# Hybrid decoder layer on 8 cores: side jobs one chunk later, and the first gate pair as third beat

## The chip, the cores and the metric

The kernel runs on the 8 cores of one Trainium2 chip, as one program with each core's own part of the sequence. The metric is the device time in microseconds of the slowest core. The engines are TensorE (PE in the profile), VectorE (DVE), ScalarE (ACT), GpSimd (POOL) and SyncE (SP), whose queue here issues every DMA.

## The reference

One layer of a decoder block over x [1, 2048, 1024] and a memory [1, 256, 1024], all float32:

```python
h = rms_norm(x, norm_g); proj = h @ w_in
u_ssm, z_ssm, q, k, v, z_attn, q_mem, z_mem, gate_logits = split(proj)
y = gelu(s5_ssm(u_ssm, ...)); y = y * sigmoid(y @ w_glu + b_glu); o_ssm = y * silu(z_ssm)
# 12 heads of 64 in 3 groups: windows 128, 512, 2048 with dilations 1, 4, 16, relative bias,
# the groups weighed against each other by their softmax sums
o_attn = dilated_attention(q, k, v, rel_bias) * silu(z_attn)
o_mem = softmax(q_mem @ k_mem.T * 128**-0.5) @ v_mem * silu(z_mem)   # 4 heads of 128
gates = sigmoid(gate_logits + b_gate)                                # 3 x 1024 columns
merged = gates[0]*(o_ssm@w_br_ssm) + gates[1]*(o_attn@w_br_attn) + gates[2]*(o_mem@w_br_mem)
return rms_norm(x + merged @ w_out, final_norm_g)
```

## The kernel before

**Work split.** Core n owns 256 tokens. There is no traffic between cores: each computes what it needs of the tokens before its own. Every product of float32 operands is made from a high part (a copy rounded to fp32r, by ACT) and a low part (the difference, by DVE or POOL), as three matmuls (`three_pass`). One unit of such work is 24 matmuls of 128 x 128 by 256 columns.

**Stage 1, the chunks.** The sequence up to the own tokens is 8 chunks of 256 tokens (`NCORES = 8`). For chunk c, PE makes 8 passes: slots 0 to 5 are u passes (inputs of the state space branch), slots 6 and 7 value passes (320 columns: values and scores of the third attention group). Chunk 0 has a prologue of its own with the own queries (`qt` passes). u passes are kept by DVE (`keep_pass`, into ev), value passes by ACT. Passes use four PSUM banks in turn, so pass p waits for the keep of pass p-4. `SLOTS` lists (chunk, slot). Each engine has its own in-order program that walks the same slots: keep the pass before, the steps of jobs (`job_slots`), the scores of the chunk, then `table_slot`.

**Jobs.** A job prepares one block of tokens: j < 8 are the chunks, 8 is the own tokens (NCORES), 9 and 10 the tokens before them that windows reach, 11 the memory (JOB_MEM). Its steps are a load of xt (the tokens by row), `sq` and `root` (ACT), `recip` (DVE), `spread` (two small PE matmuls that turn the scales into a row), `keep` (ACT, rinv), and the load of x with `split` (high and low part). For side jobs 8 to 11 the rows are first scaled (`scale`, 8 DVE instructions). There is one buffer xt, so a load of it waits for the square before. Side jobs 8 and 9 run in chunk 7, jobs 10 and 11 in the first beats (`JOB_BEATS`). `h_ready` counts split jobs.

**Tables.** The state space tables are made in 8 units of 6 groups, each over 6 slots from slot `S_TAB` on. In steps w of a unit: w0 DVE `output_rows`; w1 DVE `transposable`; w2 DVE `angles`; w3 PE the k matmuls, ACT sines, exponentials and copies of rot; w4 PE transposes, ACT kpad copies, DVE `rotations`; w5 ACT m3 copies, DVE `response`. SP stores ca at w2, rot at w5 and, at w0 of the next unit, m3 and toep (8 DMAs).

**Stage 2, the beats.** `BEATS` lists pairs of weight columns, each of 2 to 6 units: q, k0, v0, k1, v1, qm, km, vm, zm, za, zs, gate, glu, gate, br, out. A pair's weights (1 MB) are loaded by SP into one of two w_raw buffers (`load_pair(i)` waits until pair i-2 is split), split by ACT (`high`) and by DVE, or by POOL for the beats in `POOL_AT`. `N_STAY` = 6 is the pair of beat 0. w_raw lies over bpar/sx (buffer 0) and cpar/ss (buffer 1) of the tables. Between the units stand: `chunk_inputs(v)`, 12 pieces of the chunk sums (beats `V_AT`; loads `load_v`), the bias tables (`load_mirrored`, `bias_turn`, `bias_table`, at beats 1 to 6), attention (`A_AT` scores, `B_AT` turns, `C_AT` `attend`), the fold and the three thirds of the scan (`FOLD_AT`, `R_AT`, `X_AT`, `Y_AT`; `load_third`, `load_outputs` for ca3 and toep3), memory attention and the merge. The third attention group reads v2b (`load_wide_values`, 1 MB each).

**Order of SP at the end of stage 1.** In chunk 7, slot 3, it waits for the last k matmuls and rotations and loads pairs 6 and 7; then m3 and toep of the last unit, pair 8, x of job 10, `store_chunk(7)`, `load_mirrored(0)`, and beat by beat pair b+9, mirrored(b+1), and at beat 1 v(0) and v(1).

## Time and profile before

| | us |
|---|---|
| median of 2 timed runs | 762.26 |
| lowest and highest | 758.74, 765.77 |
| the profiled execution | 751.21 |
| its span, first to last instruction of the slowest core | 749.4 |
| PE busy | 678.5 (91%) |
| DVE busy | 441.0 (59%) |
| ACT busy | 391.2 (52%) |
| DMA queue's packets, share of 16 engines | 66.5% |

The spans of the eight cores lie between 737.6 and 749.4 us. The span runs from the first instruction to the last. The stretches of the slowest core: prologue to 69.3 us, chunks 1 to 7 to 261.5, beats to about 660, merge and output to the end. Matmuls are pipelined, so PE's busy time is not PE at its peak. The granted clock of PE is 1.2 or 2.4 GHz; in the profile's rows 0.5 or 1.0, or a mean.

### The profile page before, as it was taken

Reading aid. Unit: us, or ns where it says so; the run is one execution under the profiler, and the core shown is the slowest. Engines: PE = TensorE matmul, PEld = TensorE weight load, DVE = VectorE, ACT = ScalarE, POOL = GpSimd, SP = SyncE. Lnnn points to the kernel's source line nnn. Section 1 sums busy time; section 2 is a strip of 40 time slices with the busy share of each in tenths; the row PEclk is TensorE's granted clock in tenths of the full one; section 3 lists DMA queues with packets and bytes.
Section 4 is the critical chain, followed back from the end, with each engine's and each line's share of the span. In section 5 each row is a group of like instructions: output and inputs, shape, how many; then the busy total and the mean of one; then the engine's idle time right before and its main releaser. Section 6 shows DMA issues by size and latency. Waiting matters only on the chain.

```text
span 749.4 us, 12580 instructions; the slowest of 8 cores (737.6 to 749.4 us)
## 1 busy us (share of the span) xinstructions
PE 678.5 (91%) x5080; PEld 649.0 (87%) x5080; DVE 441.0 (59%) x776; ACT 391.2 (52%) x739; POOL 54.2 (7%) x19
## 2 busy tenths in 40 slices
PE   7988998999999958939799999999799998979995
PEld 7958998999999958939688998899799997979995
DVE  4685957785877363373469643554132446887764
ACT  5767366776687644322245554534123588353453
POOL 1000000000000002221124440000000000000000
PEclk9998999999999979969999999988588999999998
DMA  8899756888868998940845538674764643478741
GB/s 239 280 288 278 227 158 149 220 234 235 213 181 211 286 291 226 270 125 1 236 140 188 182 113 244 182 220 112 213 154 128 180 157 128 145 236 279 245 178 56
DMA packets 123029, 146.64 MB, mean 196 GB/s; under 512 B 35351, under 2 KB 107963, under 8 KB 113244
## 3 DMA queue, kind: packets, MB, share of 16 engines
q1 hardware_dynamic: 122972, 145.85, 66.5%
q8 instruction: 40, 0.66, 0.3%
q14 instruction: 17, 0.14, 0.1%
HBM read 115.10 MB, written 30.73 MB: 195 GB/s over the span
## 4 chain that ended last, share of the span: by engine, by line
PE 42%; DVE 22%; ACT 14%; DMA 9%; issue 7%; SPq 5%; DVEq 0%; ACTq 0%
PE bank L1895 10%; PE bank L1896 10%; PE bank L1897 10%; ACT rgh L854 3%; PE bank L2152 2%; DMA gate_d<-gst 2%; PE bank L2151 2%; DVE tmp L1305 2%; PE bank L2117 2%; DVE rgl L1335 2%; DMA w_raw<-w_all 2%; DMA toep<-toep_d 2%; ACT sm L961 1%; SPq L623 1%; DVE v_t L1648 1%
## 5 line engine op out<-in xcount | busy, mean ns | idle before, releaser
L1335 DVE TENSOR_TENSOR rgl<-w_raw,rgh 128x2048 fp32r<-128x2048 f32 (+1 forms) x36 | 80.9, 2247 | 95.5 <-ACT rgh L854 95.4
L1895 PE MATMUL bank<-hoh,rgh 128*128 128x256 f32 x416 | 128.0, 308 | 1.6 <-DVE rgl L1335 1.4
L1896 PE MATMUL bank<-hol,rgh 128*128 128x256 f32 x416 | 121.9, 293 | 0.0
L1897 PE MATMUL bank<-hoh,rgl 128*128 128x256 f32 x416 | 121.5, 292 | 0.0
L1895 PE MATMUL bank<-h1h,w1h 128*128 128x256 f32 x384 | 111.2, 290 | 5.6 <-DVE w1l L1320 3.6
L854 ACT ACTIVATE rgh<-w_raw 128x2048 fp32r<-128x2048 f32 (+1 forms) x47 | 88.4, 1881 | 41.3 <-PE bank L1897 29.4
L1896 PE MATMUL bank<-h1l,w1h 128*128 128x256 f32 x384 | 109.3, 285 | 0.0
L1897 PE MATMUL bank<-h1h,w1l 128*128 128x256 f32 x384 | 109.2, 284 | 0.0
L1895 PEld LDWEIGHTS bank<-hoh,rgh 128*128 128x128 f32 x416 | 84.6, 203 | 4.9 <-issue 2.6
L1896 PEld LDWEIGHTS bank<-hol,rgh 128*128 128x128 f32 x416 | 84.3, 203 | 2.3 <-issue 2.0
L1897 PEld LDWEIGHTS bank<-hoh,rgl 128*128 128x128 f32 x416 | 84.1, 202 | 0.0
L1895 PEld LDWEIGHTS bank<-h1h,w1h 128*128 128x128 f32 x384 | 74.2, 193 | 7.4 <-DVE h1l L1351 3.8
L830 POOL TENSOR_TENSOR rgl<-w_raw,rgh 128x2048 fp32r<-128x2048 f32 x11 | 50.8, 4614 | 341.2 <-ACT rgh L854 341.2
L1897 PEld LDWEIGHTS bank<-h1h,w1l 128*128 128x128 f32 x384 | 74.3, 193 | 0.0
L1896 PEld LDWEIGHTS bank<-h1l,w1h 128*128 128x128 f32 x384 | 74.2, 193 | 0.0
L1648 DVE TENSOR_TENSOR v_t<-bank,v_w 128x224 f32<-128x224 f32 x96 | 32.7, 382 | 54.4 <-ACT uown L1107 54.4
L1895 PE MATMUL bank<-wvh,h1h 128*128 128x320 f32 x128 | 41.4, 324 | 5.4 <-DVE wvl L1392 4.1
L1896 PE MATMUL bank<-wvl,h1h 128*128 128x320 f32 x128 | 40.6, 317 | 0.0
L1897 PE MATMUL bank<-wvh,h1l 128*128 128x320 f32 x128 | 40.5, 317 | 0.0
L1895 PE MATMUL bank<-oh,rgh 128*128 128x256 f32 x128 | 37.1, 290 | 3.2 <-issue 2.8
L1897 PE MATMUL bank<-oh,rgl 128*128 128x256 f32 x128 | 36.9, 288 | 0.0
L1896 PE MATMUL bank<-ol,rgh 128*128 128x256 f32 x128 | 36.9, 288 | 0.0
(357 smaller groups left out, 1613.1 us busy)
## 6 DMA issues: line engine op xcount, KB each, us to landing
w_raw<-w_all SPq DMA_DIRECT2D x50, 1024.0 KB, 6.9
xb<-x_all SPq DMA_DIRECT2D x13, 1024.0 KB, 7.9
xt<-x_tok SPq DMA_DIRECT2D x12, 1024.0 KB, 8.3
u_d<-ev SPq DMA_DIRECT2D x16, 384.0 KB, 8.5
v_u<-u_d SPq DMA_DIRECT2D x48, 128.0 KB
q_d<-stage SPq DMA_DIRECT2D x8, 512.0 KB, 4.9
qraw<-q_d SPq DMA_DIRECT2D x7, 512.0 KB, 9.5
ca_d<-ca SPq DMA_DIRECT2D x8, 384.0 KB, 6.7
```

The costliest lines, as they stand in the source:

```text
L623: sp.dma_start(v2_d[2 * c:2 * c + 2].rearrange("r p c -> p r c"), ev[:, c % 2, at:at + 4 * P].rearrange("p (r c) -> p r c", r=2)).then_inc ...
L830: nc.gpsimd.tensor_tensor(lo, w_raw[:, i % 2, :, 0:kt, :], hi.bitcast(F32), ALU.subtract).then_inc(w_lo_pool, 1)
L854: nc.scalar.activation(pair_parts(i)[0][:, :, 0:kt, :], w_raw[:, i % 2, :, 0:kt, :], ACT.Copy).then_inc(w_hi, 1)
L1305: link(nc.vector.tensor_tensor(out, a, b, op))
L1335: nc.vector.tensor_tensor(lo, w_raw[:, i % 2, :, 0:kt, :], hi.bitcast(F32), ALU.subtract).then_inc(w_lo, 1)
L1648: ins = nc.vector.tensor_tensor(v_t[:, e, 2 * g:2 * g + 2, :, :], val[:, 2 * g:2 * g + 2, :, :], w[:, g, :, :].unsqueeze(2).to_broadcast(( ...
L1895: nc.tensor.matmul(out, ah, bh, start=(start and n == 0), stop=False)
L1896: nc.tensor.matmul(out, ah, bl, start=False, stop=False)
L1897: mm = nc.tensor.matmul(out, al, bh, start=False, stop=(stop and n == len(pairs) - 1))
L2117: mm = nc.tensor.matmul(psum[3 + a][:, NC * e:NC * (e + 1)], v_m3[:, i, g, :], v_u[:, i, g, :], start=True, stop=True)
L2151: nc.tensor.matmul(out, ca3[:, g, :], xs[:, TG * o + g, :], start=True, stop=False)
L2152: mm = nc.tensor.matmul(out, toep3[:, g, :], uown[:, TG * o + g, :], start=False, stop=True)
```

## The change

- **Side jobs.** They no longer run in chunk 7 and the first beats. `SIDE_JOB` squares job 8, 9, 10, 11 in slot 6 of chunks 2, 3, 4, 5; root, recip and spread follow in slots 3, 5, 7 of the next chunk, keep in slot 0 of the one after. `NORMS` is the order of xt loads, and counts of semaphores go by `norm_at`. Their scales have buffers of their own (`r_side`, `rinv_side`) and the second half of bank 4. `split` is now two steps, `high` on ACT in slot 1 and `low` on DVE in slot 2. Job 8 is scaled in chunk 6, slot 6 and split in chunk 7, slots 2 and 3; job 9 in chunk 7, slots 4, 6, 7; job 10 at beats 0 and 1; job 11 at beats 3 and 7.
- **Prologue.** Job 1's split comes after the `qt` loop, and the pieces of P_V in steps 1 to 4.
- **Tables.** `S_TAB` 12 to 13; ACT's sines move to w4, behind the kpad copies; `rotations` to w5, behind `response`; SP stores rot at w0 of the next unit. `scores_low` is in slot 3.
- **Stores and loads.** `store_chunk` becomes `store_inputs` (slot 0) and `store_values` (slot 1) with semaphores of their own. x is loaded in slot 3 for chunk c+3. v_w has two DMAs and its own semaphore that DVE waits for, and DVE's product of v_t is one instruction instead of two.
- **Order after chunk 7.** Pair 6 and x of job 10 in slot 4; rot, m3 and toep of the last unit, then pair 7 in slot 5; then store_inputs(7), pair 8, v(0), store_values(7), mirrored(0), v(1), and then the beats.
- **Beats.** Gate pair 0 becomes beat 2, k0 to zs come one later (with their weights in `w_all`), the other gates keep their index. `V_AT`, `A_AT`, `B_AT`, `C_AT` and `POOL_AT` move by one; `FOLD_AT`, `R_AT`, `X_AT`, `Y_AT` and what follows stay. `load_wide_values(1)` is at beat 18 instead of 17, `load_outputs(1)` stays at 18.

The diff, cut to its core:

```diff
-BEATS = ([("q", g) for g in range(2)] + [("k0", 0), ("v0", 0), ("k1", 0), ("v1", 0)]
+BEATS = ([("q", g) for g in range(2)] + [("gate", 0)] + [("k0", 0), ("v0", 0), ("k1", 0), ("v1", 0)]
          + [("qm", i) for i in range(2)] + [("km", i) for i in range(2)] + [("vm", i) for i in range(2)]
          + [("zm", i) for i in range(2)] + [("za", i) for i in range(3)] + [("zs", i) for i in range(3)]
-         + [("gate", i) for i in range(GATES_FIRST)] + [("glu", i) for i in range(3)]
+         + [("gate", i) for i in range(1, GATES_FIRST)] + [("glu", i) for i in range(3)]
...
-V_AT = (2, 3, 4, 4, 5, 5, 5, 6, 7, 8, 9, 10)
-A_AT = (5, 7, 9, 11)
-A2_AT = {14: 4, 17: 5}
-B_AT = (6, 8, 10, 12, 15, 18)
-C_AT = (7, 9, 11, 13, 16, 19)
+V_AT = (1, 2, 3, 4, 5, 6, 6, 7, 8, 9, 10, 11)
+A_AT = (6, 8, 10, 12)
+A2_AT = {15: 4, 18: 5}
+B_AT = (7, 9, 11, 13, 16, 19)
+C_AT = (8, 10, 12, 14, 17, 20)
...
-POOL_AT = tuple(range(1, 12))
+POOL_AT = tuple(range(2, 13))
...
-    SPREAD_BANK = [4] * (NCORES + 1) + [5] * 3
-    S_TAB, PER = 12, 6
-    ALL_TAB = (6, 8, 9, 10, 11)
+    S_TAB, PER = 13, 6
+    ALL_TAB = (6, 9, 10, 11, 12)
+    SIDE_JOB = {2: NCORES, 3: NCORES + 1, 4: NCORES + 2, 5: NCORES + 3}
+    NORMS = [0, 1, 2, 3] + [j for c in range(3, 7) for j in (SIDE_JOB[c - 1], c + 1)]
...
+        if chunk == 0:
+            return {6: [("root", 1), ("recip", 1)], 7: [("spread", 1)]}.get(slot, [])
+        if chunk == NCORES - 1:
+            return {0: [("keep", NORMS[-2]), ("keep", chunk)], 2: [("high", NCORES)], 3: [("low", NCORES)],
+                    4: [("scale", NCORES + 1)], 6: [("high", NCORES + 1)], 7: [("low", NCORES + 1)]}.get(slot, [])
+        at = {0: [("keep", chunk)], 1: [("high", chunk + 1)], 2: [("sq", chunk + 1), ("low", chunk + 1)],
+              3: [("root", chunk + 1)], 5: [("recip", chunk + 1)], 7: [("spread", chunk + 1)]}
+        if chunk in SIDE_JOB:
+            at[6] = [("sq", SIDE_JOB[chunk])]
+        if chunk - 1 in SIDE_JOB:
+            side = SIDE_JOB[chunk - 1]
+            for slot_, what in ((3, "root"), (5, "recip"), (7, "spread")):
+                at[slot_].insert(0, (what, side))
+        if chunk - 2 in SIDE_JOB:
+            at[0].insert(0, ("keep", SIDE_JOB[chunk - 2]))
+        if chunk == NCORES - 2:
+            at[6] = [("scale", NCORES)]
+        return at.get(slot, [])
...
+    JOB_BEATS = {0: [("scale", NCORES + 2)], 1: [("high", NCORES + 2), ("low", NCORES + 2)], 3: [("scale", JOB_MEM)],
+                 7: [("high", JOB_MEM), ("low", JOB_MEM)]}
...
-                if 0 <= u < NU and w == 5:
-                    keep_rotations(u)
                 if 1 <= u <= NU and w == 0:
                     u -= 1
+                    keep_rotations(u)
                     keep_inputs(u)
                     keep_responses(u)
...
-                if i == 0 or s == KS:
-                    load_x(c + 2)
+                if s in (KS, N_P1 - 1):
+                    load_x(2 + (s == N_P1 - 1))
+                if i == 3 and c < NCORES - 1:
+                    load_x(c + 3)
                 if s == N_P1 - 1:
                     load_tokens(2)
                     load_queries(1)
+                if i == 0 and c:
+                    store_inputs(c - 1)
                 if i == 1 and c:
-                    store_chunk(c - 1)
+                    store_values(c - 1)
                 table_slot(s)
-                if i == 3 and c < NCORES - 1:
+                if i == 3 and c < NCORES - 2:
+                    load_tokens(SIDE_JOB[c] if c in SIDE_JOB else c + 2)
+                if i == 4 and c < NCORES - 1:
+                    load_queries(c + 1)
+                if i == 7 and c in SIDE_JOB:
                     load_tokens(c + 2)
-                    load_queries(c + 1)
-                if i == 2 and c == NCORES - 1:
-                    load_tokens(NCORES + 1)
-                if i == 5 and c == NCORES - 1:
-                    load_tokens(NCORES + 2)
-                if c == NCORES - 1 and i == 3:
+                if c == NCORES - 1 and i == 4:
 
                     sp.wait_ge(k_mm, NU)
                     sp.wait_ge(ba_ready, NU)
+                    sp.wait_ge(ang_done, N_ANG * (NU - 1) + 2)
+                    load_pair(N_STAY)
+                    load_x(NCORES + 2)
+                if c == NCORES - 1 and i == 5:
+
+                    sp.wait_ge(ca_ready, NU)
                     sp.wait_ge(rot_ready, NU)
-                    load_pair(N_STAY)
                     load_pair(N_STAY + 1)
+            store_inputs(NCORES - 1)
             load_pair(N_STAY + 2)
...
-            load_x(NCORES + 2)
-            store_chunk(NCORES - 1)
...
-                        sp.wait_ge(ev_stored[e], 64 * NCORES // 2)
+                        sp.wait_ge(u_stored[e], 32 * NCORES // 2)
+                    sp.wait_ge(v_stored[0], 32 * NCORES // 2)
+                    sp.wait_ge(m3_kept, 16 * NU)
+                    sp.wait_ge(rot_kept, 16 * NU)
...
+            load_v(0)
+            store_values(NCORES - 1)
             load_mirrored(0)
+            load_v(1)
...
-                if b == 1:
-                    load_v(0)
-                    load_v(1)
                 for v in chunks_at(b):
                     if v < NV - 2:
                         load_v(v + 2)
-                if b == 1:
-                    load_tokens(JOB_MEM)
-                if b == 4:
+                if b == 2:
                     load_x(JOB_MEM)
...
-                if b == 12:
+                if b == 13:
                     load_wide_scores()
                     load_wide_values(0)
                 if b == 15:
                     load_outputs(0)
-                if b == 17:
+                if b == 18:
...
-                if what == "split":
+                    act.wait_ge(x_spread, norm_at(j) + 1 + (j >= NCORES))
+                    if 2 <= j < NCORES:
+                        act.wait_ge(p1_cols, kept_count(pass_at(j - 2, KS - 1)))
+                    if j == NCORES:
+                        act.wait_ge(bias_kept, 16)
+                    nc.scalar.activation(rinv_of(j), spread_of(j), ACT.Copy).then_inc(x_kept, 1)
+                if what == "high":
...
-                if w == 3:
+                if w == 4:
...
+                        nc.scalar.activation(kpad[:, g, (CH - 1) * HG:],
+                                             psum[7][32 * (g % 4):32 * (g % 4) + HG, P * (g // 4):P * (g // 4 + 1)],
+                                             ACT.Copy).then_inc(k_out, 1)
+                if w == 4:
...
-                if k == 0:
-                    job_step("split", 1)
-                if k == 2:
+                if k == 1:
                     act.wait_ge(w_loaded[P_V % 2], 16 * (P_V // 2 + 1))
-                if k >= 2:
-                    for e in range(4 * (k - 2) // 3, 4 * (k - 1) // 3):
-                        high_piece(P_V, e)
+                if 1 <= k <= KD // 2:
+                    for e in range(2):
+                        high_piece(P_V, 2 * (k - 1) + e)
             first_scores_high(KD - 1)
+            job_step("high", 1)
...
-                if c and i == 2:
+                if c and i == 3:
...
+                dve.wait_ge(vw_loaded[v % 2], 32 * (v // 2 + 1))
+                if v == 0:
+                    dve.wait_ge(v_stored[1], 32 * NCORES // 2)
...
-                        w = v_w[:, v % 2, 2 * a:2 * a + 2, e, :].rearrange("p g (h j) -> p g h j", h=2)
-                        for g in range(2):
-                            ins = nc.vector.tensor_tensor(
-                                v_t[:, e, 2 * g:2 * g + 2, :, :], val[:, 2 * g:2 * g + 2, :, :],
-                                w[:, g, :, :].unsqueeze(2).to_broadcast((P, 2, NSL, 16)), ALU.mult)
-                        link(ins)
+                        w = v_w[:, v % 2, e, 2 * NCO * a:2 * NCO * (a + 1)].rearrange("p (h j) -> p h j", h=4)
+                        link(nc.vector.tensor_tensor(v_t[:, e, :, :, :], val,
+                                                     w.unsqueeze(2).to_broadcast((P, 4, NSL, 16)), ALU.mult))
...
-                pe.wait_ge(v_loaded[i], 96 * (v // 2 + 1))
+                pe.wait_ge(v_loaded[i], 80 * (v // 2 + 1))
...
```

## Rows read from the trace of the kernel before

**Rows 1.** Windows view, chunk 7: stretch, its length, busy us (instructions), PE clock, DMA share, GB/s.

```profile
234.30:261.50 27.20, 26.64 (x217) 25.84 (x215) 13.82 (x29) 17.74 (x40) 0.00 (x0) 1.00 0.88 239
```

**Rows 2.** Waits of PE: us in total, times, longest.

```profile
PE bank L1895 <- DVE hpl L1351: 11.3, 1, 11.3
PE bank L1911 <- DVE r_tok L1341: 9.3, 2, 8.7
PE bank L2117 <- DMA v_w<-rot_d: 5.1, 1, 5.1
PE bank L2151 <- DMA toep<-toep_d: 4.8, 1, 4.8
PE bank L1895 <- DVE wvl L1392: 4.1, 1, 4.1
...
PE bank L2095 <- DMA mirrored<-bias_d: 2.7, 1, 2.7
```

**Rows 3.** Timeline of PE, end of chunk 7, start of beat 0: start, us, instruction.

```profile
251.35 0.36 PE L1895 MATMUL bank<-h1h,w1h 128*128 128x256 f32 x1
...
254.31 0.31 PE L1895 MATMUL bank<-wvh,h1h 128*128 128x320 f32 x1
...
261.06 0.31 PE L1896 MATMUL bank<-wvl,h1h 128*128 128x320 f32 x1
...
271.92 0.41 PE L1895 MATMUL bank<-hoh,rgh 128*128 128x256 f32 x1
272.13 0.41 PE L1896 MATMUL bank<-hol,rgh 128*128 128x256 f32 x1
```

**Rows 4.** Timeline of ACT: one table unit's burst, and half a square.

```profile
182.04 0.56 ACT L958 ACTIVATE ss<-sx 128x432 f32<-128x432 f32 x1 [4.64 <-DVE sx L1411]
...
183.08 1.28 ACT L961 ACT_TABLE_LOAD   x1
184.37 1.59 ACT L961 ACTIVATE sm<-steps,sm_l 128x72 f32<-128x72 f32 x6
...
187.15 0.36 ACT L972 ACTIVATE rot<-sc 128x192 f32<-128x192 f32 x1
...
188.10 1.72 ACT L981 ACTIVATE kpad<-bank 16x128 f32<-16x128 f32 x6
...
193.44 1.06 ACT L866 ACTIVATE xt<-xt 128x1024 f32<-128x1024 f32 x1
```

**Rows 5.** Timeline of the SP queue: start, us of issue, what.

```profile
194.42 4.20 SPq L587 DMA_DIRECT2D toep_d<-kpad  x8
...
251.84 2.07 SPq L523 DMA_DIRECT2D w_raw<-w_all  x2
...
254.69 12.43 SPq L587 DMA_DIRECT2D toep_d<-kpad  x8
...
512.52 4.26 SPq L713 DMA_DIRECT2D rot<-rot_d  x2
...
520.31 3.96 SPq L723 DMA_DIRECT2D toep<-toep_d  x1
```

**Rows 6.** DMA issues, whole span: KB each, median us from issue to landing.

```profile
w_raw<-w_all SPq DMA_DIRECT2D x50, 1024.0 KB, 6.9
...
xt<-x_tok SPq DMA_DIRECT2D x12, 1024.0 KB, 8.3
u_d<-ev SPq DMA_DIRECT2D x16, 384.0 KB, 8.5
...
toep<-toep_d SPq DMA_DIRECT2D x3, 0.5 KB, 11.2
```

**Rows 7.** Chain of work in order of time: `attend` of the third group.

```profile
486.72 3.49 PE bank L2240 x32
```

**Rows 8.** Costliest groups: DVE's and ACT's half of a split; busy, mean ns.

```profile
L1335 DVE TENSOR_TENSOR rgl<-w_raw,rgh 128x2048 fp32r<-128x2048 f32 (+1 forms) x36 | 80.9, 2247 | 95.5 <-ACT rgh L854 95.4
...
L854 ACT ACTIVATE rgh<-w_raw 128x2048 fp32r<-128x2048 f32 (+1 forms) x47 | 88.4, 1881 | 41.3 <-PE bank L1897 29.4
```

155 lines of the change are left out of this document (71 added, 84 removed).

## The prediction

> **What bounds the kernel now.** I read the page first, then the waits of TensorE, then stretches by time, then ScalarE's and the SP queue's timelines where TensorE had waited. I name ScalarE ACT, VectorE DVE and TensorE PE, as the profile does. PE is busy 91% of the span (first part of the page), so the kernel is PE's own work plus the holes in it. In a chunk of the first stage PE works 26.6 of 27.2 us at the full clock while the DMA engines are 88% busy [rows 1]; there is little to win there and something to lose. The holes are elsewhere [rows 2]: 9.3 us before the spread of a job (8.7 of it one hole, between the last chunk and the first beat), 2.7 us for a mirrored bias, 11.3 us for hpl (the split of job 10) and 5.1 us for v_w, all between the last chunk and the end of beat 5: 28.4 us. After them PE runs at 1.2 GHz for a while: matmuls of 256 columns start 0.21 us apart (271.92, 272.13), where 24 of them in 2.96 us make 0.12 [rows 3], so a unit of 24 takes about 5.1 instead of 2.9 us. Three or so units are hit: 7 us. The change is aimed at these 35 us. Outside them stand 4.1 us before the first value pass and 4.8 us for toep3 in beat 19 [rows 2].
>
> **How stages are timed below.** A u pass is 24 matmuls from 251.35 to the first of the next at 254.31, 2.9 to 3.0 us; a value pass is half of 254.31 to 261.37, 3.5 us [rows 3]. A unit of a beat is like a u pass, so a beat of two units is 5.9 us. "T2+13" is 13 us after chunk 2's first pass starts.
>
> **Part 1, the prologue: -1 us.** The split of job 1 leaves the loop that keeps the turned queries, on ACT (1.9 us) and DVE (2.3 us; a copy or a difference of 2048 columns, [rows 8]). It comes right after, under two value passes of 7 us together. In its place the pieces of wv are wanted from k = 1, when their load may not have landed. Bounds: 0, and the whole hole of 4.1 us [rows 2]. I take 1, since the queries' stores pace this loop too.
>
> **Part 2, the chunk stage: +11 us.** The four side jobs (8 to 11) bring 4 loads of xt, 4 squares of 2.2 us (two of 1.06 and the reads of their sums, [rows 4]), roots, spreads and keeps into chunks 2 to 7. They leave ACT with some 3 us more per chunk. That fits on average. What doesn't fit is an order. In chunk 2 the SP queue reaches the load of xt for job 8 only behind slot 3's table stores. Those wait for rotations(0), now one slot later. Step by step: the k matmuls are done at T2+3.6; ACT has job 3's split and scores first and then its table burst, which is kpad 1.7, a table load 1.3, and 5.5 from ss to the last rot copy (182.04 to 187.51), 8.5 in all [rows 4]: T2+12.5. DVE's rotations: 13.5. ACT squares job 3, then copies m3: 15.7. Eight toep stores take 4.2 us of issue at best [rows 5]: about 20.5, the load issues at 21 and lands 8.3 us later [rows 6], at 29.5. ACT reached `sq` of job 8 at about T2+17 and stands there. Behind it in its order are the keep of value pass (2,6), the second table burst of 8.5 us and the keep of (2,7): square done 31.5, keep 32, burst 40.5, keep 41. PE wants that bank (pass p mod 4) for pass (3,3), at 27.2 + 3 x 2.95 = 36. PE waits 5 us, where in the kernel before ACT is ahead by a slot. In chunks 3 and 4 the same load has no table stores ahead of it and the burst lies in slots 5 and 3, away from the value keeps: I put 0 there. Chunk 5 is as chunk 2 again (table unit 5 begins in slot 3), with ACT a little later: 6 us in chunk 6. DVE, which waits for the same burst in rotations, gives a further 1 us each time (an estimate). Against it, about 2 us of small waits (ca, ev) go, with scores_low and the tables a slot later. 5 + 6 + 2 - 2 = 11. Bounds: +4 if both loads land some 4 us sooner; +20 if the wait in front of PE also makes DVE late for the banks of u passes and the clock drops after each hole.
>
> A table load shows as 1.28 us with the next instruction right behind it (183.08, then 184.37) [rows 4], so the burst is 8.5 us. The Trainium skill (ScalarE: Activation LUTs, What ACT_TABLE_LOAD costs) puts each switch at about 2.66 us, half of it a drain; this trace shows no such drain. By the page both bursts would be 1.4 us longer per switch.
>
> **Part 3, the transition: -10 us.** What is gained: job 8 is split in slots 2 and 3 of chunk 7 and pair 6 (the first beat's weights) is loaded at T7+14, on a wait for the two sines, against 251.84 (T7+17.5) before; it lands before the last pass ends at T7+26.5 to 27. The 8.7 us hole goes. Job 10 is split in beat 1 with x loaded long before: the 11.3 us hole goes. v_w has semaphores of its own and DVE, not PE, waits for it: the 5.1 us go.
>
> What takes its place is the order of the SP queue. Pair 7 is now issued behind rot, m3 and the eight toep stores of the last table unit. Those took 12.4 us of issue with 2 MB of loads just in front (251.84, then 254.69) and 4.2 without (194.42) [rows 5]; here 2 MB go 6 us ahead, so I take 6 to 7: rot at T7+19.3, toep done 26.5, pair 7 issued 26.5, landed 7 to 8 us later [rows 6] at 34, split by ACT and DVE (1.9 and 2.3, [rows 8]) at 38. Beat 0 ends at 33: PE waits 5 us. Then store_inputs(7), pair 8, and load_v(0), which waits for those stores to land (8.5 us, [rows 6]; T7+38.5) and itself issues for some 4 us, seven DMAs where there were six. PE wants v(0) at the end of beat 1 (T7+44) and gets it at 47.5. It then wants mirrored(0), issued behind store_values(7) at 46.5 and landed by 52 (an estimate: 5.5 us, a little under the 6.9 of a weight load, [rows 6]), not by 49.5. Together 5.5 us. Pair 9 is issued only after load_v(1), at T7+51, and lands at 59. ACT waits for it (`high`) ahead of keep_chunk_inputs(0), and DVE has weigh_chunks(0) (5 us), low of pair 9, low of job 10 and only then bias_table(0): done at T7+72. PE, which is through gate beat 2 at 60 and fits in chunk_inputs(1), waits for bias_table(0) before bias_turn(1): 10.5 us idle. From there I find each load early enough. New holes 5 + 5.5 + 10.5 = 21, and 4 for the clock after them: 25 against 35.4, -10. The gate pair moved to beat 2 costs PE nothing, it is the same two units (ACT gets one more table load, while it would wait for pair 9); without it PE would meet that wait 5.9 us earlier. One product of v_t in place of two saves DVE well under 1 us where weigh_chunks(0) is on the path; I put 0. Bounds: 0, if pair 7 meets the slow toep issue (12.4) and everything behind moves by it; -25, if SP's issues run at their quick values and pair 9 lands before PE asks.
>
> **Part 4, beats 17 to 20: +7 us.** FOLD_AT, R_AT, X_AT and Y_AT keep their indices, so their moment in time is the same. C_AT and load_wide_values(1) go one beat on. The SP queue stands at load_third(2) until scan_third(1) is done (512.52) [rows 5]. Before, the 1 MB load of v2b had gone out in beat 17, ahead of this wait. Now it is in beat 18, between a weight pair and ca3/toep3, whose landing is already what PE waits 4.8 us for [rows 2]. From 512.52 to the landing 11.2 us after 520.31 [rows 5, 6] some 3.5 MB move in 19 us; another 1 MB is worth 4 to 5. The attention matmuls that filled PE before this wait (3.5 us, [rows 7]) now stand behind it. 4 + 3.5 = 7 rounded down. Bounds: 0, if v2b flows beside the others, and +11, with the clock low for longer.
>
> **The sum.** -1 + 11 - 10 + 7 = +7 us on the profiled execution's 751.2 us, 758. The timed runs of the kernel before have a median of 762.3, 11 above the profiled one; on that scale the forecast is 769. Within 2% is 747 to 777.5, which is about what a measurement of this kernel can tell from no change.
>
> **The rivals.** (a) Slower: the xt chain of part 2 decides. It holds if the load of job 8 lands after about T2+25; then every us of lateness of ACT is one of PE. At +20 instead of +11, and with the slow toep issue in part 3 (0), the kernel is at 762 - 1 + 20 + 0 + 7, 788; the xt chain alone, at +20, gives 778. For it: toep issue takes 12.4 us when much is in flight [rows 5]. Against: before, no square of chunks 2 to 6 waited for xt, and 88% busy DMA engines [rows 1] leave some room. (b) Faster: SP runs ahead. If toep issues stay at 4.2 us and xt lands by T2+25, part 2 is +2, part 3 is -22, part 4 +3: -18, 744. For it: holes of 28.4 us are real and their named causes are taken away. Against: each thing that SP must do before pair 9 is in its order whatever the speed. (c) The change does nothing that counts: v(0), pair 9 and the bias wait simply replace hpl, and xt is hidden; 762. (d) The Trainium skill's table cost: each of the two critical bursts holds two switches. Worked with a row of this kernel, if a switch cost twice its 1.28 us on ACT, the stalls of part 2 would grow by 2 x 2 x 1.3, 5 us: 774. The page is the one named above (ScalarE: Activation LUTs); by that rule the trace does not agree.
>
> **How the numbers follow.** Forecast case (small net loss) 0.35; (c) 0.13; (d) 0.02; (a) 0.32, of which 0.02 stays under 777; (b) 0.18, of which 0.02 stays above 747. So faster by over 2% 0.16, within 2% 0.54, slower 0.30. The range 747 to 785 leaves out (b)'s fast end and the worst of (a).
>
> **What would show it.** Right: PE waits on ACT's ev keep (L914's line) in chunks 3 and 6 of some 5 us, with ACT standing before its squares for xt; no wait for hpl or the 8.7 us before the spread; waits on rgl of pair 7 after beat 0 and on the bias table after beat 2; a wait for toep3 over 8 us. Wrong: chunks all at 27 us (part 2 falls), the first four beats without holes (part 3 is then near -25), toep3's wait unchanged (part 4 falls).

## The result, and the profile after

| us | before | after |
|---|---|---|
| median of the timed runs | 760.75 (10) | 772.83 (12) |
| lowest and highest | 751.1, 775.87 | 767.85, 778.06 |
| the profiled execution | 751.21 | 773.3 |
| span of its slowest core | 749.4 | 771.5 |
| PE busy, slowest core | 678.5 (91%) | 690.2 (89%) |

The ratio is 1.0215 (95% interval 1.016 to 1.0269): slower by 16 us. Some executions of a program, whatever the kernel, are some per cent longer, with a lower granted clock on the cores of one die; the medians here are over all executions, the ratios leave those out, and of e2, e5 and e9 that leaves one execution each (767.0, 767.12 and 762.1 us). The forecast was 769, with 747 to 785 as the range, and most of its chance on "within 2%". The time is in the range; that the loss is over 2% is not shown, as the interval begins below 2%.

The waits of PE in the kernel after (core 6; us in total, times, longest) answer to [rows 2]:

```profile
PE bank L2183 <- DMA toep<-toep_d: 13.1, 1, 13.1
PE bank L1928 <- DVE rgl L1369: 10.6, 6, 5.8
PE bank L1928 <- ACT ev L947: 10.2, 2, 5.6
PE bank L2127 <- DVE bias L1657: 8.5, 1, 8.5
PE bank L2149 <- DVE t L1686: 5.0, 4, 3.1
...
PE bank L2127 <- DMA mirrored<-bias_d: 2.4, 1, 2.4
PE bank L2176 <- DVE sv L1726: 2.4, 1, 2.4
```

The waits for hpl (11.3), for v_w (5.1) and the 8.7 us before the spread of [rows 2] are gone. In their place stand ACT's keep of value passes (10.2), pair 7 (5.8 of the rgl waits), the bias table (8.5), and toep3 has grown from 4.8 to 13.1.

To see where the time went I cut both kernels at three instructions that both have. Windows view of the kernel after: from the first u pass to the last value pass, on to the first matmul of the scans' outputs (xs,ca), and on to the last of them (uown,toep); then the same cuts before:

```profile
12.77:272.10 259.33, 241.15 (x1830) 231.52 (x1830) 183.76 (x362) 181.37 (x372) 1.29 (x1) 0.96 0.81 232
272.10:504.76 232.66, 206.10 (x1502) 190.72 (x1501) 120.19 (x188) 89.71 (x200) 51.65 (x11) 0.93 0.62 177
504.76:593.07 88.31, 74.97 (x435) 70.92 (x435) 23.63 (x29) 18.61 (x31) 0.00 (x0) 0.69 0.47 134
```

```profile
12.99:261.50 248.51, 235.90 (x1818) 225.97 (x1818) 173.87 (x342) 170.35 (x354) 1.29 (x1) 0.98 0.82 227
261.50:497.17 235.67, 203.82 (x1518) 191.66 (x1517) 127.63 (x253) 102.08 (x221) 50.75 (x11) 0.93 0.62 181
497.17:568.97 71.80, 67.00 (x431) 63.84 (x430) 25.33 (x33) 19.52 (x30) 0.00 (x0) 0.75 0.64 188
```

The chunks take 10.8 us more, the middle only 3.0 less, the scans 16.5 more. Those are two slowest cores, and cores differ: the eight spans after lie between 751.6 and 771.5 us. So the table below, which all that follows uses, takes the mean over the eight cores of each profiled execution, cut at the same three instructions. "Holes" is time with no matmul under way; "clock" is what the granted clock took: the sum of stretches at 1.2 GHz times the half that was missing (a stretch of 7 us counts 3.5), and where the records have 0.81, the fifth that was missing. A hole at the low clock counts in both. Both are worked out from the records of each core.

| kernel | chunks (holes, clock) | middle (holes, clock) | scans (holes, clock) |
|---|---|---|---|
| before | 248.6 (13.3, 4.7) | 233.3 (28.0, 15.4) | 71.3 (3.7, 17.8) |
| after | 259.0 (17.4, 11.3) | 229.6 (25.4, 16.5) | 82.6 (10.8, 23.1) |
| e1_tokens_first | 250.4 (11.6, 6.7) | 228.6 | 84.8 |
| e2_pair7_first | 258.9 | 226.2 (23.7, 15.2) | 81.6 |
| e3_bias_first | 258.7 | 225.1 (20.8, 13.3) | 81.5 |
| e9_bias_and_act | 260.5 | 218.2 (15.3, 10.3) | 80.9 |
| e10_pool_later | 259.4 | 224.1 (21.0, 13.4) | 83.4 |
| e4_group3_back | 258.9 | 229.1 | 71.1 (3.2, 18.4) |
| e5_v2b_back | 259.1 | 228.1 | 76.5 (6.2, 19.2) |
| e6_side_only | 258.7 | 233.4 (25.4, 17.7) | 70.4 |
| e7_gate_only | 248.9 | 228.0 (19.8, 16.7) | 83.9 (11.0, 24.4) |
| e12_gate_old_scans | 249.2 | 228.1 | 71.1 |
| e11_repairs_old_beats | 251.1 | 230.1 (24.3, 16.4) | 70.6 |
| e8_all_orders | 250.5 (12.8, 5.3) | 216.8 (11.4, 13.0) | 70.1 (3.7, 16.8) |

So the change is +10.4 in the chunks, -3.7 in the middle, +11.3 in the scans: +18, of which the timed ratio shows 16. What comes behind the scans, to the last matmul, takes 172.9 us before and 172.8 after. My sum had +10, -10, +7.

The timed ratios to the kernel before (95% interval) are e1 1.0105 (1.0003 to 1.0207), e4 1.0033 (0.994 to 1.0126), e6 1.0088 (1.0057 to 1.0119), e7 1.0064 (1.0041 to 1.0087), e8 0.9756 (0.9722 to 0.979), e10 1.0121 (0.9974 to 1.0269), e11 0.9959 (0.9928 to 0.999), e12 0.9899 (0.9843 to 0.9956). The median of the kernel before moved between 756 and 766 from one set of runs to the next, so effects of some us are read from the stretches. Of e3 there is one run (767.52 us, beside 753.37 for the kernel before), and for e2, e5 and e9 there is no ratio: their effects are read from the stretches alone.

### The profile page after: what moved, and what is told of

Its sections match the earlier page's. It is cut to its first block, busy times and chain, and to the rows that moved or that the text cites. A ratio compares the mean times of both kernels' runs of the same rounds, so it can differ in the third digit from the quotient of the medians.

```text
span 771.5 us, 12553 instructions; the slowest of 8 cores (751.6 to 771.5 us)
## 1 busy us (share of the span) xinstructions
PE 690.2 (89%) x5080; PEld 656.4 (85%) x5080; DVE 441.7 (57%) x728; ACT 388.9 (50%) x737; POOL 55.1 (7%) x19
## 4 chain that ended last, share of the span: by engine, by line
PE 41%; DVE 19%; ACT 15%; DMA 11%; SPq 7%; issue 6%; DVEq 0%; ACTq 0%
PE bank L1928 9%; PE bank L1930 9%; PE bank L1929 9%; SPq L610 3%; ACT rgh L887 3%; DMA xt<-x_tok 2%; PE bank L2184 2%; PE bank L2183 2%; DMA gate_d<-gst 2%; ACT xt L899 2%; ACT sm L1005 1%; DVE rgl L1369 1%; PE bank L2149 1%; DMA toep<-toep_d 1%; DVE xb L1381 1%
## 5 line engine op out<-in xcount | busy, mean ns | idle before, releaser
L1369 DVE TENSOR_TENSOR rgl<-w_raw,rgh 128x2048 fp32r<-128x2048 f32 (+1 forms) x36 | 85.1, 2364 | 101.7 <-ACT rgh L887 101.6
L1928 PE MATMUL bank<-h1h,w1h 128*128 128x256 f32 x384 | 113.8, 296 | 14.3 <-ACT ev L947 10.2
L1929 PE MATMUL bank<-h1l,w1h 128*128 128x256 f32 x384 | 111.7, 291 | 0.0
L1930 PE MATMUL bank<-h1h,w1l 128*128 128x256 f32 x384 | 111.6, 291 | 0.0
L1928 PEld LDWEIGHTS bank<-h1h,w1h 128*128 128x128 f32 x384 | 76.8, 200 | 16.1 <-ACT ev L947 10.6
L1929 PEld LDWEIGHTS bank<-h1l,w1h 128*128 128x128 f32 x384 | 77.0, 200 | 0.0
L1930 PEld LDWEIGHTS bank<-h1h,w1l 128*128 128x128 f32 x384 | 76.7, 200 | 0.0
L1683 DVE TENSOR_TENSOR v_t<-bank,v_w 128x448 f32<-128x448 f32 x48 | 29.6, 617 | 59.1 <-ACT uown L1141 59.1
L899 ACT ACTIVATE xt<-xt 128x1024 f32<-128x1024 f32 x24 | 25.1, 1052 | 29.0 <-DMA xt<-x_tok 29.0
L2183 PE MATMUL bank<-xs,ca 128*128 128x32 f32 x96 | 26.4, 366 | 13.1 <-DMA toep<-toep_d 13.1
```

The lines of the kernel that those rows point to most:

```text
L899: nc.scalar.activation(xt[:, e, :], xt[:, e, :], ACT.Square, accum_out=root_of(j)[:, e:e + 1]).then_inc(x_sq, 1)
L1369: nc.vector.tensor_tensor(lo, w_raw[:, i % 2, :, 0:kt, :], hi.bitcast(F32), ALU.subtract).then_inc(w_lo, 1)
L1683: link(nc.vector.tensor_tensor(v_t[:, e, :, :, :], val, w.unsqueeze(2).to_broadcast((P, 4, NSL, 16)), ALU.mult))
L1928: nc.tensor.matmul(out, ah, bh, start=(start and n == 0), stop=False)
L1929: nc.tensor.matmul(out, ah, bl, start=False, stop=False)
L1930: mm = nc.tensor.matmul(out, al, bh, start=False, stop=(stop and n == len(pairs) - 1))
```

## Experiments: the two halves of the change

`e6_side_only`: the changed kernel with the lists of beats as before.

```diff
-V_AT = (1, 2, 3, 4, 5, 6, 6, 7, 8, 9, 10, 11)
+V_AT = (2, 3, 4, 4, 5, 5, 5, 6, 7, 8, 9, 10)
-BEATS = ([("q", g) for g in range(2)] + [("gate", 0)] + [("k0", 0), ...
+BEATS = ([("q", g) for g in range(2)] + [("k0", 0), ...
...
```

A_AT, A2_AT, B_AT, C_AT, POOL_AT, the orders of weights and the beats of the wide loads go back alike. JOB_BEATS stays as changed.

> The changed kernel with all lists of beats (BEATS, V_AT, A_AT, A2_AT, B_AT, C_AT, POOL_AT, the orders of weights and the two beats of wide loads) as before: the side jobs and the new order of loads and stores in chunks alone, no gate pair in beat 2. Theory: the chunk stage keeps its 259 us (248.6 before) with both holes, as it has nothing to do with the lists; the scans take 71 to 72 us (82.6 in the changed kernel); in the transition the chunk inputs and the bias table are wanted a beat sooner, so its holes (20 us on the slowest core) grow by 3 to 6 us. Time 3 to 8 us under the changed kernel. Rival (the chunk stage's loss comes with the gate pair's weights or PSUM banks): the chunk stage falls to 250.

`e7_gate_only`: the kernel before with the lists of the changed one, except `V_AT`. In the changed kernel the first pieces of the chunk sums come one beat earlier than before, not later (beats 1 and 2 for 2 and 3); e7 has the old `V_AT` moved one beat on, (3, 4, 5, 5, 6, 6, 6, 7, 8, 9, 10, 11). And in `scale`

```diff
+                    dve.wait_ge(x_loaded[X_SLOT[j]], 16 * job_use(j))
```

> The kernel before with the gate pair as the third beat and the lists one beat on, and its side jobs, loads and stores of before (one wait added for DVE, which scales job 10 once its load has landed). Theory: the chunk stage stays at 248 to 250 us; the holes of the transition stay in kind (8.7 us before the spread, about 11 us for hpl, one beat later or shorter by up to 5.9 us, as a beat of work stands ahead of it); the scans take 81 to 83 us, as in the changed kernel. Time 760 to 770. Rival (the scans' loss comes from the side jobs' part, which shifts DVE and SP against PE): the scans keep 71 to 73 us and this kernel is at least 3 us faster than before.

Measured: e6 762.61 us, e7 761.68. In the chunks and the scans the halves separate: the side jobs cost 10.1 us in the chunks, the gate pair with its lists 12.6 in the scans, the whole of the third column. e6 is some 10 us under the changed kernel, where 3 to 8 were expected.

In the middle the gate pair brings 5.3 us, and the side jobs as they stand nothing (233.4 against 233.3). But this is not a clean reading of what moving them is worth. On all eight cores of e6 PE waits 4.9 us for the low half of the memory tokens (core 7):

```profile
PE bank L1928 <- DVE hml L1386: 4.9, 1, 4.9
```

Neither the kernel before nor the changed one has this wait. Job 11 is split in beat 7 in e6, and the old lists want it in beat 8, the new ones in beat 9; the kernel before splits it in beat 6. What the moved jobs bring with job 11 split a beat sooner was not run.

My expectation for e7 missed one thing. Its waits of PE (core 3):

```profile
PE bank L2152 <- DMA toep<-toep_d: 12.0, 1, 12.0
PE bank L1912 <- DVE r_tok L1341: 7.8, 2, 7.2
...
PE bank L2205 <- ACT tsc L1130: 3.2, 2, 3.0
```

No wait for hpl is left in it, on any core, though job 10 is still prepared in the beats. Cover for job 10 is what the gate pair gives; moving the jobs was not needed for that. It costs a 3.0 us wait at scores instead. The middle of e7, 228.0, is even 1.6 us shorter than that of the changed kernel, which has the moved jobs, the new order of SP and the earlier chunk sums on top.

## Experiments: the chunks

`e1_tokens_first`:

```diff
-                table_slot(s)
                 if i == 3 and c < NCORES - 2:
                     load_tokens(SIDE_JOB[c] if c in SIDE_JOB else c + 2)
+                table_slot(s)
```

> The changed kernel, but in slot 3 of a chunk the SP queue issues the load of xt ahead of the table stores, not behind them. In the changed kernel the load for job 8 went out at 117.46, behind rot, m3 and eight toep stores (111.43, 5.12 us), and ACT stood 11.76 us for it, up to 124.36; PE then had holes of 5.6 us in chunk 3 and 4.6 us in chunk 6, and 1.9 us before the spread of r_side in chunk 4. Theory (the order of the SP queue makes xt late): the load goes out at least 5 us earlier, ACT's wait falls below 5 us, the two holes shrink to under 1.5 us each, the clock stays up behind them, and the time falls by 8 to 12 us. Rival (ACT has too much work in these chunks: four squares, four roots and keeps beside two table bursts of 8.5 us): ACT's wait for xt falls too, but at least half of both holes stays, and the time falls by 3 us or less. Rival (the loads are late by bandwidth): the landing takes 5 us longer as it now runs beside other loads, and nothing is gained.

First the kernel after. The SP queue around the load of xt for job 8, and ACT, which wanted it (timelines, core 6):

```profile
111.43 5.12 SPq L610 DMA_DIRECT2D toep_d<-kpad  x8
...
117.46 0.36 SPq L560 DMA_DIRECT2D xt<-x_tok  x1
```

```profile
112.31 0.29 ACT L903 ACTIVATE r_tok<-r_tok,eps 128x2 f32<-128x2 f32 x1
124.36 1.06 ACT L899 ACTIVATE xt<-xt 128x1024 f32<-128x1024 f32 x1 [11.76 <-DMA xt<-x_tok]
...
126.46 0.51 ACT L947 ACTIVATE ev<-bank,r_tok 128x320 f32<-128x320 f32 x1
126.87 1.72 ACT L997 ACTIVATE kpad<-bank 16x128 f32<-16x128 f32 x6
...
135.39 0.53 ACT L947 ACTIVATE ev<-bank,r_tok 128x320 f32<-128x320 f32 x1
```

ACT stands 11.76 us with two keeps of value passes behind it, one before and one after a burst of 8.5 us (126.87 to 135.39). PE, at 130.39, waits for the second keep. The same rows in e1 (core 4):

```profile
109.58 0.34 SPq L560 DMA_DIRECT2D xt<-x_tok  x1
...
111.03 7.07 SPq L610 DMA_DIRECT2D toep_d<-kpad  x8
```

```profile
115.38 1.06 ACT L899 ACTIVATE xt<-xt 128x1024 f32<-128x1024 f32 x1 [3.32 <-DMA xt<-x_tok]
...
128.78 0.53 ACT L947 ACTIVATE ev<-bank,r_tok 128x320 f32<-128x320 f32 x1
```

The load goes out 7.9 us earlier in the span, ACT waits 3.3 instead of 11.8, and both holes are gone: no core keeps one over 1.5 us there. The chunks fall from 259.0 to 250.4, 5.8 us less of holes and 4.6 of clock, which overlap. ACT's own amount of work is thus not the bound, and the landing is no later for it (5.8 us from 109.58). The median was 770.14 us, 2.7 under the changed kernel, less than the 8 to 12 expected; by the ratio (1.0105 against 1.0215) it is 8. In its profile the scans and what follows took longer than in the others, at a lower clock (the records of cores 4 and 5 have 0.81 for most of the time from 552 to 714 us), so the 8.6 us of the stretch is the better figure.

## Experiments: the middle

`e2_pair7_first`: in chunk 7, slot 5,

```diff
+                if c == NCORES - 1 and i == 5:
+                    sp.wait_ge(ca_ready, NU)
+                    sp.wait_ge(rot_ready, NU)
+                    load_pair(N_STAY + 1)
                 table_slot(s)
```

with the same lines behind `table_slot` gone.

> The changed kernel, but in slot 5 of chunk 7 the SP queue issues the load of weight pair 7 ahead of the last table unit's stores (rot, m3 and eight toep stores, 6.3 us of issue), not behind them. Theory: the hole of 5.8 us after beat 0, in which PE waits for the low half of pair 7, goes, but v(0), mirrored(0), pair 9 and ACT's and DVE's order behind them stay where they are in time, so that the holes behind (2.4 us for mirrored, 3.1 us before chunk_inputs, 8.5 us for the bias table) grow by as much: the time falls by 0 to 3 us. Rival (every hole of the transition stands for itself): the time falls by 5 to 7 us and the other three holes keep their length.

The middle falls by 3.4 us, a little more than the 0 to 3 expected, the part up to the first matmul on hmh by 2.0 (142.6 to 140.6). The hole after beat 0 (4.2 to 7.4 us on the eight cores) is gone, but a wait at chunk_inputs(0) for v(0) of 2.5 to 6.7 us stands where there was one of 2 for mirrored. The hole of 8.1 to 8.5 us for the bias table is left as it was. Holes of a queue do not stand for themselves.

`e3_bias_first`, in DVE's beats, and `e9_bias_and_act`, the same with ACT's:

```diff
+                if b == 1:
+                    bias_table(0)
                 for v in chunks_at(b):
                     weigh_chunks(v)
                 low(b + N_STAY + 2)
...
-                if 1 <= b <= len(ATT):
+                if 2 <= b <= len(ATT):
                     bias_table(b - 1)
```

```diff
+                if b == 1:
+                    keep_chunk_inputs(late[0])
                 high(b + N_STAY + 2)
-                for v in late:
+                for v in late if b != 1 else ():
                     keep_chunk_inputs(v)
```

> The changed kernel with one order of beat 1 alone: DVE makes the first bias table ahead of weigh_chunks(0), low of pair 9 and hpl; ACT keeps its order (the high half of pair 9, then keep_chunk_inputs(0)). With both orders turned the transition took 130.3 us, mean of the cores, 142.6 in the changed kernel, and neither the wait of 3 to 6 us in chunk_inputs nor that of 8.1 to 8.5 us for the bias table was left. Theory (two waits with two causes, DVE's order and ACT's): the wait for the bias table goes, the one of 3 to 6 us in chunk_inputs stays, and the transition takes 134 to 136 us. Rival (DVE's order alone decides): the transition takes 130 to 132. Rival (the wait in chunk_inputs grows by what the other loses): 138 or more.

> The changed kernel with two orders of beat 1 alone: DVE makes the first bias table ahead of weigh_chunks(0), the low half of pair 9 and hpl; ACT keeps chunk_inputs(0) ahead of the high half of pair 9, whose load it stood 11.24 us for (up to 304.16). POOL_AT, pair 7 and the chunks stay. In the changed kernel PE waits 3.1 us in chunk_inputs and 8.1 to 8.5 us for the bias table; with the low half of beat 2's pair on DVE instead of POOL the latter was 3.9 to 4.1. Theory (both waits are the order behind pair 9's load): both holes go, the transition falls from 142.6 us to 131 to 133, mean of the cores. Rival (the low half of pair 9, for which DVE stands behind POOL for 4.2 us, is itself what PE meets next): one of 4 us or more takes their place, and the transition stays at 136 or more.

`e10_pool_later`:

```diff
-POOL_AT = tuple(range(2, 13))
+POOL_AT = tuple(range(3, 13))
```

> The changed kernel with POOL_AT from 3 to 12 in place of 2 to 12: the low half of the weight pair of beat 2 is made by DVE (2.29 us in the changed kernel's rows) and not by POOL (4.51 us). In the changed kernel POOL's subtraction at 311.05 (4.51 us) overlaps DVE's subtraction of the same size at 311.22, which takes 6.49 us instead of 2.29; behind it DVE makes hpl and then the bias table, for which PE waits 8.5 us. Theory (DVE's instruction stands still while POOL's, which began first, reads the same memory): DVE's one at 311 takes 2.3 us, the bias table is done 4.2 us earlier, the hole falls from 8.5 to about 4.3 us, and the time falls by 4 to 6 us with the clock behind it. Rival (the 6.49 us has another cause, such as a late semaphore or a busy DMA side): the row keeps 6 us or more, and the time stays within 1 us or grows by the 2.3 us that DVE has more to do. The Trainium skill (SBUF — State Buffer) says that a DVE instruction with two inputs from this memory and a GpSimd instruction that reads it share a pair of ports under an exclusive lock, and that the later one blocks; by that rule the theory holds.

The kernel after, DVE's and POOL's timelines (core 6), ahead of the 8.5 us hole that ends with the bias table:

```profile
306.46 0.62 DVE L1683 TENSOR_TENSOR v_t<-bank,v_w 128x448 f32<-128x448 f32 x1 [16.27 <-ACT uown L1141]
...
311.22 6.49 DVE L1369 TENSOR_TENSOR rgl<-w_raw,rgh 128x2048 fp32r<-128x2048 f32 x1
317.63 2.28 DVE L1386 TENSOR_TENSOR hpl<-xb,hph 128x2048 fp32r<-128x2048 f32 x1
319.83 0.41 DVE L1654 COPY bias<-bank 128x256 f32<-128x256 f32 x1
```

```profile
311.05 4.51 POOL L863 TENSOR_TENSOR rgl<-w_raw,rgh 128x2048 fp32r<-128x2048 f32 x1 [254.07 <-ACT rgh L887]
```

DVE first stood 16.27 us until ACT had kept chunk_inputs(0), which ACT did only after pair 9's high half; then its subtraction took 6.49 us, where the same form took 2.28 right behind. POOL's, begun 0.17 us earlier, ended at 315.56. In e10 (core 1) POOL has nothing there:

```profile
312.73 2.28 DVE L1369 TENSOR_TENSOR rgl<-w_raw,rgh 128x2048 fp32r<-128x2048 f32 x1
314.93 2.28 DVE L1386 TENSOR_TENSOR hpl<-xb,hph 128x2048 fp32r<-128x2048 f32 x1
317.13 0.42 DVE L1654 COPY bias<-bank 128x256 f32<-128x256 f32 x1
```

The instruction takes 2.28 us and the hole falls from 8.1 to 8.5 us to 3.9 to 4.1 on all eight cores; the middle gains 5.5. DVE stood still for POOL. The Trainium skill (SBUF — State Buffer, Who interferes with whom) says that an instruction of VectorE with two inputs from SBUF contends with a GpSimd instruction that reads SBUF, and that the one issued first has the shared ports while the other is blocked. These rows agree with it: 6.49 us against 2.28 is 4.2 us more, and POOL's instruction ran on for 4.3 us after DVE's had begun.

e3 takes the wait for the bias table away, keeps that of 4.0 to 6.7 us in chunk_inputs, as the theory of two causes has it, but leaves 2.3 to 2.6 us for the low half of pair 9, which PE meets next: 138.7 up to hmh instead of the 134 to 136 expected. That is the figure of the second rival (138 or more), but its reason, a growing wait in chunk_inputs, is the smaller part: that wait goes from 4.3 to 5.2 us in the mean. e9 takes both away: 130.3, a little under the 131 to 133 expected, and the middle falls by 11.4 us. With the bias table made ahead of pair 9's low half, PE's hole for that half is at most 1.6 us; e8, which has POOL moved as well, gains only 1.4 more in the middle with pair 7's repair on top.

## Experiments: the scans

`e5_v2b_back` and `e4_group3_back`:

```diff
-                if b == 18:
+                if b == 17:
                     load_wide_values(1)
```

and, for the second, besides,

```diff
-A2_AT = {15: 4, 18: 5}
-B_AT = (7, 9, 11, 13, 16, 19)
-C_AT = (8, 10, 12, 14, 17, 20)
+A2_AT = {14: 4, 17: 5}
+B_AT = (7, 9, 11, 13, 15, 18)
+C_AT = (8, 10, 12, 14, 16, 19)
```

> The changed kernel with one line back: the values of the wide keys (v2b, 1 MB) are loaded in beat 17, not 18; the order of the attention and of A2, B and C stays as changed. Over the eight cores of the profile, the stretch from the first scan matmul (xs,ca) to the last one (uown,toep) took 71.3 us before, 82.6 in the changed kernel, and 71.1 with the whole order of beats 14 to 20 taken back. Theory (two causes of about one size: the load in front of ca3/toep3 costs 4 to 5 us of the wait of 13.1 us, the attention that no longer fills PE ahead of it costs 4): the wait falls to about 8 us and the stretch to 76 to 78 us. Rival (only the load counts): the wait falls to 4 to 5 us and the stretch to 71 to 73. Rival (only the order of the attention counts): the stretch stays at 81 to 83.

> The changed kernel with the order of beats 14 to 20 of the kernel before: A2_AT {14: 4, 17: 5}, B_AT ending in 15 and 18, C_AT ending in 16 and 19, and the values of the wide keys (v2b) loaded in beat 17. In the changed kernel SP is freed at 522.25, then issues rot, a weight pair, v2b (1 MB), ca3 (5.66 us for one) and toep3, which PE waits 13.1 us for; before it waited 4.8 us. Theory (both the load of v2b in front and the attention behind cost): the wait for toep3 falls to 4 to 6 us, and the time falls by 8 to 11 us. Rival (the wait is long because chunk stage and transition leave the beats in another phase against DVE's scans): it stays over 9 us, and the time falls by less than 4 us.

The SP queue in the kernel after, once scan_third(1) lets it go (its timeline, core 6). In [rows 5] the same release is at 512.52 and toep at 520.31:

```profile
522.25 3.19 SPq L748 DMA_DIRECT2D rot<-rot_d  x2
525.49 2.85 SPq L546 DMA_DIRECT2D w_raw<-w_all  x1
528.39 0.59 SPq L780 DMA_DIRECT2D v2b<-v_d  x1
529.19 5.66 SPq L757 DMA_DIRECT2D ca<-ca_d  x1
535.30 3.94 SPq L758 DMA_DIRECT2D toep<-toep_d  x1
```

In the kernel before, v2b had gone out ahead of the release, and the issue of ca was short (its timeline, core 7):

```profile
495.62 0.38 SPq L745 DMA_DIRECT2D v2b<-v_d  x1
...
519.31 0.69 SPq L722 DMA_DIRECT2D ca<-ca_d  x1
```

From SP's release to PE's next matmul it is 24.0 us (522.25 to 546.24), before 19.3 (512.52 to 531.84). In e4 (core 2) v2b is ahead of the release again, and one issue of ca takes 0.67 us instead of 5.66:

```profile
494.75 0.43 SPq L780 DMA_DIRECT2D v2b<-v_d  x1
519.66 2.70 SPq L748 DMA_DIRECT2D rot<-rot_d  x2
522.41 2.41 SPq L546 DMA_DIRECT2D w_raw<-w_all  x1
525.03 0.67 SPq L757 DMA_DIRECT2D ca<-ca_d  x1
```

e5: the wait for toep3 is 4.5 to 7.8 us on the eight cores (8.1 to 13.1 in the changed kernel), the scans 76.5 us; both causes count. The load is worth 6.1 us (4.6 of holes, 3.9 of clock), the order of the attention another 5.4 (3.0 of holes). e4 has the scans of the kernel before, 71.1. Its wait for toep3 is at most 5.0 us, and its ratio, 1.0033, is 14 us under that of the changed kernel, with a wide interval; 8 to 11 were expected, and the stretch shows 11.5.

## Experiments: together

`e8_all_orders` has the edits of e1, e2, e9, e10 and e4 at once. `e11_repairs_old_beats` has those of e1, e2 and e3 and POOL one pair later, with the beats as before. `e12_gate_old_scans` is e7 with the edit of e4.

> The changed kernel with every repair at once: xt's load ahead of the table stores; pair 7 ahead of the last unit's stores; the bias table of beat 1 on DVE ahead of weigh_chunks, and ACT keeping chunk_inputs(0) ahead of the high half of pair 9; POOL_AT from 3; beats 14 to 20 in the order of before. By stretches, mean of the eight cores: the chunk stage 250.4 us as with the first repair alone (259.0 changed), the transition up to the first hmh matmul 142.6 less 4.2 (POOL) less 2 (pair 7) less the 4 us that are left of the bias table's hole, 132; the scans 71.1. Theory (each hole has its own cause and the repairs add up): 20 to 25 us under the changed kernel, 748 to 753, faster than the kernel before by 1 to 2%. Rival (the order of the SP queue in the transition bounds it: v(0), mirrored, pair 9, v(1)): the transition stays at 138 or more and the time at 754 to 760.

> The side jobs lagging a chunk, with the repairs (xt's load ahead of the table stores; pair 7 ahead of the last unit's stores; bias table ahead of weigh_chunks; the first pair in POOL's hands one later), but the beats as before: no gate pair in beat 2. The changed kernel with all repairs and the gate pair ran in 738.2 us. Theory (the gate pair is cover: 5.9 us of PE work while pair 9, job 10 and the bias table are made): without it the transition has 4 to 8 us more of holes, and the time is 742 to 748. Rival (with the orders repaired the cover is worth nothing): within 2 us of 738.

> The kernel before with the gate pair as the third beat, but beats 14 to 20 in the old order (A2_AT, the ends of B_AT and C_AT, v2b in beat 17): no side jobs moved. With the gate pair and the shifted lists the kernel before took 761.7 us, its chunk stage 248.9, its transition 139.95 with no wait for hpl (11.3 us before), its scans 83.9. Theory (gate pair in the transition gains, the shifted order of group 3 loses, and they are independent): chunk stage 249, transition 140, scans 70 to 72, time 747 to 752, faster than before by 0.5 to 1.5%. Rival (the gain of the transition is given back behind it, by the scans or the memory stage, whatever the order): time 756 or more.

| | us | ratio to before |
|---|---|---|
| e8 | 738.23 | 0.9756 (0.9722 to 0.979) |
| e11 | 753.18 | 0.9959 (0.9928 to 0.999) |
| e12 | 748.66 | 0.9899 (0.9843 to 0.9956) |

The three stretches of e8 (windows view, core 1):

```profile
12.95:263.85 250.90, 239.33 (x1831) 229.35 (x1832) 184.31 (x363) 181.74 (x372) 1.29 (x1) 0.97 0.84 240
263.85:484.18 220.33, 208.40 (x1504) 192.71 (x1505) 113.66 (x188) 89.38 (x201) 46.80 (x10) 0.92 0.67 184
484.18:553.68 69.50, 64.93 (x431) 61.79 (x430) 23.55 (x29) 19.45 (x30) 0.00 (x0) 0.78 0.61 178
```

The repairs bring 8.5, 12.8 and 12.5 us in the three stretches, 34 in all; the ratios, 0.9756 against 1.0215, say 35. I had expected 748 to 753 us; it is 738. Between the stretches they add up. Within the middle they overlap: alone, e2, e10 and e9 brought 3.4, 5.5 and 11.4 us there, which is 20.3, and together 12.8. It beats the kernel before by 2.4%, with the same arithmetic. In its middle PE is busy 208.40 of 220.33 us. e12 came out as expected (747 to 752): the gate pair with the old order of the scans is 1% faster than the kernel before without any side job moved. e11 did not (742 to 748 expected): its middle is 13.3 us longer than that of e8, where 4 to 8 were expected of the gate pair. In e11 PE asks for mirrored(0) as soon as beat 1 is done, as chunk_inputs(0) no longer stands between, and it has the wait for hml that e6 has:

```profile
PE bank L2128 <- DMA mirrored<-bias_d: 10.6, 1, 10.6
...
PE bank L1929 <- DVE hml L1385: 4.9, 1, 4.9
```

(waits of PE in e11, core 2). So the 13.3 is not the gate pair's alone: 4.9 of it is a hole from job 11's split in beat 7, and e11 also lacks ACT's order in beat 1. How the rest divides is open.

## Why the prediction came out as it did

**Prologue, -1.** Right: the hole before the value passes falls from 4.4 to 3.2 us (mean of the cores).

**Chunks, +11.** The mechanism is shown by e1, step by step: the order of SP's queue makes xt late, ACT stands for it (11.8 us), two keeps and a burst are queued behind, PE waits 5.6 us in chunk 3 (5 forecast) and 4.6 in chunk 6 (6 forecast); means over the cores 4.9 and 3.6. With chunk 2 beginning at 94.0 on core 6, the load of job 8 landed at T2+30 (29.5 forecast), PE came to its hole at T2+36 (36) and the second keep was done at T2+42 (41). With the prologue the sum is +10.4, forecast +10. The parts were not right: I had no hole before the spread of the side jobs (2.6), took 2 us of small waits as saved where about 6 went, put 2 on DVE and nothing on the clock. The clock took 6.6 us.

**Middle, -10.** This is the step that failed: it is -3.7. The old holes went, and the new ones are nearly as many as I added up, 19.5 us against 21, but not as I placed them (means of the cores): pair 7 5.5 (5 forecast), v(0) and mirrored(0) together 1.5 (5.5), and behind the gate pair 12.5 (10.5). Of these 12.5 the forecast had the bias table, 8.2, but let PE pass chunk_inputs(1) without a wait. There it waits 4.3 us for weigh_chunks(0), which waits for ACT's keep behind pair 9's load.

Three things made the sum wrong. I read the holes of before from one core: its 28.4 us are about 24 in the mean, and its 8.7 before the spread is 6.4, from 4.5 to 9.1. I took the clock from 7 down to 4, where the records of the whole middle have 15.4 before and 16.5 after: with new holes nearly as many as the old ones, the clock did not recover. And "from there I find each load early enough" missed the 2.4 us that PE now waits for DVE's sv in every kernel with the shifted order of the third group (it is gone in e4, e6, e8, e11 and e12). Taking that order back in e4 shortened the middle by 0.5 us only, with 1.1 us more of clock. In all, holes fell by 2.6 us, where I had 7.4, and the clock rose by 1.1, where I had 3 less. For 4.2 of the bias table's 8.2 us I had the wrong reason: DVE stood for POOL, not for its own work.

**Scans, +7.** The two causes are right, and their holes too: 4 for the load of v2b (e5: 4.6), 3.5 for the attention (e4 against e5: 3.0). The term was mis-sized by the clock: PE works on at 1.2 GHz behind the longer hole, 23.1 us of clock against 17.8, so the two are worth 6.1 and 5.4 in time.

**The sum.** +7 forecast, +18 in the traces, 16 by the ratio; of the missing 11, 6 lie in the middle and 4 in the scans. The forecast of 769 is closer to 772.83 than that, since it was laid on a median of 762.26 of two runs, and ten give 760.75. Rival (a), that xt's chain decides, had the right place, and its condition was met (a landing after T2+25), but the wrong size, as the chunks came to +10 and not +20. Rival (b) falls, with toep3 and xt both late, and (c) too: the chunks and the scans each lose over 10 us. Rival (d), the table load's cost, falls too: a table load is 1.28 us in all kernels, with the next instruction right behind it where nothing else holds it (128.60, then 129.90).

## What to carry to other kernels

A job moved into idle slots costs what stands behind it in the in-order queues, not its own length: ask of each step which load it needs, what SP issues ahead of that load, and what the engine has queued behind the step. Here one such order was worth 8.6 us, two orders in one beat 11.4, and one load a beat too late 6.1, while the idea itself was sound: with the orders mended the kernel is 2.4% faster than before. Repairs of holes that follow one another overlap, so measure them together too. When a job is moved, move its last step with the beat that needs it: e6 and e11 pay 4.9 us where it was not. When a hole in PE is priced, price the clock behind it too, and read the hole on all cores, not only on the slowest.
